# A hybrid encoder layer on eight cores: the depthwise convolution as banded products over four token phases

**Trace summary.** One profiled execution on the slowest core, in us unless ns is written; L12 is line 12 of the kernel. 1 busy time (PEld: TensorE's weight loads), 2 busy tenths in 40 slices (PEclk: granted clock), 3 DMA queues, 4 the chain that ended last, 5 costly groups with the idle time before them and its releaser, 6 DMA issues.

```text
span 2387.7 us, 50090 instructions; the slowest of 8 cores (2372.1 to 2387.7 us)
## 1 busy us (share of the span) xinstructions
PE 1760.8 (74%) x18166; PEld 962.0 (40%) x18166; DVE 1075.6 (45%) x2054; ACT 1439.0 (60%) x1742; POOL 363.4 (15%) x245
## 2 busy tenths in 40 slices
PE   1655555688829585697888978989988889975665
PEld 1444333357616463363333434434434334432222
DVE  2645443513122343205777245665245665245763
ACT  2656555466527465686666667778777778742320
POOL 1223332202044433002000011000002000002000
PEclk9877777689869787758999999999998999987898
DMA  9722320354952341262222631213531212542236
GB/s 226 202 85 85 124 65 27 66 73 55 110 94 73 106 110 43 77 186 76 67 72 76 190 112 51 61 54 89 160 114 49 61 55 76 163 128 72 80 106 194
DMA packets 121520, 233.60 MB, mean 98 GB/s; under 512 B 9600, under 2 KB 65184, under 8 KB 120260
## 3 DMA queue, kind: packets, MB, share of 16 engines
q1 hardware_dynamic: 104052, 185.27, 26.3%
q0 software_dynamic: 17232, 45.13, 10.8%
HBM read 236.16 MB, written 34.09 MB: 113 GB/s over the span
## 4 chain that ended last, share of the span: by engine, by line
PE 46%; DVE 17%; DMA 11%; ACT 10%; issue 7%; POOL 6%; DVEq 1%; SPq 1%; ACTq 0%; POOLq 0%; PEldq 0%; PEld 0%
PE ps L876 11%; PE ps L863 10%; PE ps L1107 10%; PE ps L1129 6%; DMA arena<-x_rot 4%; DMA arena<-w_dn_p 3%; PE ps L915 2%; ACT arena L1765 2%; DMA arena<-w_o_p 2%; ACT arena L1859 2%; PE ps L778 2%; POOL arena L632 2%; DVE arena L1636 1%; DVE arena L1638 1%; ACT arena L2002 1%
## 5 line engine op out<-in xcount | busy, mean ns | idle before, releaser
L1859 ACT ACTIVATE arena<-ps 128x1024 bf16<-128x1024 f32 x1024 | 1011.5, 1027 | 326.7 <-PE ps L863 320.1
L863 PE MATMUL ps<-arena 64*128 64x512 bf16 x2048 | 435.0, 420 | 242.6 <-ACT arena L1859 236.7
L876 PE MATMUL ps<-arena 128*128 128x65 bf16 x8192 | 461.9, 203 | 27.8 <-DVE arena L1352 23.0
L876 PEld LDWEIGHTS ps<-arena 128*128 128x128 bf16 x8192 | 332.3, 102 | 294.0 <-issue 294.0
L1107 PE MATMUL ps<-arena 128*128 128x512 bf16 x1408 | 377.4, 398 | 45.8 <-DVE arena L1638 43.2
L863 PEld LDWEIGHTS ps<-arena 64*128 64x128 bf16 x2048 | 103.0, 94 | 491.5 <-issue 464.0
L1736 ACT ACTIVATE arena<-arena 128x8 f32<-128x8 f32 (+5 forms) x127 | 38.2, 300 | 287.7 <-DVE arena L1187 100.1
L1129 PE MATMUL ps<-arena 128*128 128x512 bf16 x704 | 180.6, 386 | 22.3 <-DVE arena L1672 15.2
L1107 PEld LDWEIGHTS ps<-arena 128*128 128x128 bf16 x1408 | 121.9, 101 | 173.6 <-issue 88.1
L719 POOL DMA_DIRECT2D out<-arena x16 | 8.8, 547 | 1089.4 <-DVE arena L1691 1089.4
L778 PE MATMUL ps<-arena 128*128 128x128 bf16 x512 | 56.2, 308 | 133.8 <-DVE arena L1285 81.3
(11 more groups left out here) (142 smaller groups left out, 1873.9 us busy)
## 6 DMA issues: line engine op xcount, KB each, us to landing
arena<-wup_s SPq DMA_DIRECT2D x220, 256.0 KB, 2.6
arena<-wdn_s SPq DMA_DIRECT2D x176, 256.0 KB, 3.3
arena<-x_rot SPq DMA_DIRECT2D x32, 1024.0 KB, 10.6
wup_s<-w_up_p POOLq DMA_DIRECT2D x4, 2816.0 KB, 70.8
arena<-w_dn_p SPq DMA_DIRECT2D x22, 512.0 KB, 4.3
arena<-w_ada_p POOLq DMA_DIRECT2D x8, 1024.0 KB, 13.0
arena<-x_rot SPq DMA_DIRECT2D x16, 512.0 KB, 3.7
x_s<-arena POOLq DMA_DIRECT2D x16, 512.0 KB, 3.0
```

What stands on the lines that cost most here:

```text
L863: mm = e.matmul(ps[:, 2 * (G % 2) + kv, :], lhsT=kT[hp, kt * 128:(kt + 1) * 128], rhs=qT[hp, qb, :], start=True, stop=True)
L876: mm = e.matmul(ps[:, 4 + kv, j * 65:(j + 1) * 65], lhsT=P[G % NP][:, kv, j * 128:(j + 1) * 128], rhs=Vx[:, kt, kv, :], start=(kt == 0 and ...
L1859: e.activation(out=P[G % NP], in_=ps[:, 2 * (G % 2):2 * (G % 2) + 2, :], func=AF.Exp, scale=0.125).then_inc(S("exp_rdy"), 1)
```

**Timings so far.**

- time, median of 3 runs: 2390.61 us (2390.40 to 2390.84)
- profiled execution, slowest core (5): 2389.55 us, span 2387.7 us
- cores' spans: 2372.1 to 2387.7 us, granted clock 0.860 to 0.877
- busy share of the span: PE 74%, PEld 40%, DVE 45%, ACT 60%, POOL 15%
- instructions: 50090, of them PE 18166, DVE 2054, ACT 1742, POOL 245
- chain of waits, by engine: PE 46%, DVE 17%, DMA 11%, ACT 10%, issue 7%, POOL 6%

**Reference program.**

```
u = adaln_modulate(x, shift1, scale1);  q, k, v, glu = split(u @ w_in)
q = axial_rope(rms_norm(q));  k = axial_rope(rms_norm(k))
attn = rms_norm(gqa_attention(q, k, v))          # 8 query heads, 2 kv heads, 8192 keys
a, g = split(glu);  h = a * sigmoid(g)
h = depthwise_conv(h, conv_dw_w, conv_dw_b)      # 31 taps along the tokens, 512 channels
h = layer_norm(h, conv_ln_g, conv_ln_b)          # over the channels
h = rms_norm(silu(h) @ w_conv_pw2)               # per group of 64 channels
x = layer_norm(ALPHA * x + gate1 * (concat(attn, h) @ w_o))
u = adaln_modulate(x, shift2, scale2)
val, gt = split(depthwise_conv(u @ w_up, ffn_dw_w, ffn_dw_b))   # 3 taps
x = layer_norm(ALPHA * x + gate2 * ((gelu(gt) * val) @ w_down))
```

**Modification.**

- The convolution works on four token phases (token index modulo 4). `Hq` holds for each of 16 groups of 32 channels a 128-row operand, 4 phases by 32 channels, over 520 columns of four tokens each. A banded weight `dg[:, g, s]` of 128x128 couples the four input phases of column n + s to the four output phases of column n, for s = 0 to 8, so that nine matmuls do the 31 taps of 128 columns of 4 tokens, 32 channels at a time. The output of a matmul is four runs of 32 columns, one a phase, in the bank. A block is then four tiles by phase (row q holds tokens 4n + q). Phase A has two ticks, each two channel groups (18 matmuls), for each of four banks: 36 ticks in all, 98 in the job.
- The banded weights are made by four VectorE products over 128x4608 from a table of tap values `ws` (f32, loaded by SyncE after the barrier) and an identity of 32.
- The GLU writes, by two VectorE instructions, a staging buffer `hg` by phase; SyncE then moves it into `Hq` by 16 transfers from SBUF to SBUF for each pair of units (32 partitions by 2 x 128 bf16 each), 32 for the halo. These `shuffle` calls stand in SyncE's loop behind the next loads of x and rope tables and wait for the GLU of the position before.
- The normalisation's gain and shift go to VectorE: two fused instructions a tile in place of one there and two on GpSimd. bn_stats of a block are taken together at the end of A (`conv_stats`).
- The up-weight casts are issued by GpSimd in the projections, behind the k rope of positions 3, 6, 9 and 12.
- In the projections the statistics of p + 2 are taken in position p, between the k and the q rope; their root stands ahead of the q square on ScalarE, the last q root behind `normalise`; the squares and sine products have one buffer in place of two; a flush of transposes moves behind the last quarter's transposes on TensorE.

```diff
+def conv_qs(c):
+    return (2, 3) if c == 4 else (0, 1, 2, 3)
 def conv_ticks(ph, c):
     n = conv_nt(c)
-    return {"A": 4 * n, "B": n + 1, "C": n, ...
+    return {"A": 2 * n, "B": n + 1, "C": n, ...
...
-        Hp = AR.alloc([4, HW], BF16)
+        Hq = AR.alloc([16, HW // 4], BF16)
...
+            def shuffle(q, i):
+                u = GUNIT[(q, i)]
+                if i % 2 == 0 or (q == HALO and i == 1):
+                    return
+                e.wait_ge(S("glu_h"), u + 1)
+                H4 = Hq.rearrange("p (i cc) n -> p i cc n", i=4)
+                for cc in range(4):
+                    for p in range(4):
+                        src = slice(32 * cc, 32 * cc + 32)
+                        dst = slice(32 * p, 32 * p + 32)
...
+                            n0 = 128 * OWNPOS.index(q) + (5 if p == 0 else 4)
+                            e.dma_start(out=H4[dst, i - 1:i + 1, cc, n0:n0 + 128], in_=hg[v % 2][src, :, p, :]).then_inc(S(f"h_mv{v % 2}"), 16)
...
                     load_rope(p + 1)
+                if p >= 1:
+                    for k in GS[p - 1]:
+                        shuffle(*k)
...
+            e.dma_start(out=ws, in_=ws_d).then_inc(S("ws_in"), 16)
...
             for r in range(NRU):
                 rope_pool(r)
+                for i in range(4):
+                    if r == KUNIT[(3, 6, 9, 12)[i]]:
+                        cast_wup(i)
...
-            def affine(c):
...
-                cast_wup(2 * (c - 6))
-                cast_wup(2 * (c - 6) + 1)
...
+                for gg in range(4 * part // parts, 4 * (part + 1) // parts):
+                    g = 4 * k + gg
+                    shifts = range(1, 9) if c == 4 else range(9)
+                    for s in shifts:
+                        n0 = s - 1 if c == 4 else 128 * c + s
+                        mm = e.matmul(ps[:n, bk, :].rearrange("p (q gg c) -> p q gg c", q=4, gg=4)[:, :, gg, :], lhsT=Hq[:, g, n0:n0 + n], rhs=dg[:, g, s, :], start=(s == shifts[0]), stop=(s == 8))
...
+                    mine(e.scalar_tensor_tensor(out=ho[:, 1:4, :], in0=t4[:, 0:3, :], scalar=1.0, in1=p4[:, 0:3, :], op0=ALU.add, op1=ALU.mult))
+                    last = e.scalar_tensor_tensor(out=ho[:, 0, :], in0=t4[:, 3, :], scalar=1.0, in1=p4[:, 3, :], op0=ALU.add, op1=ALU.mult)
...
                 flush_out(sum(1 for x_ in RPOS if x_ < p))
+                if p + 2 < NPOS:
+                    stats(p + 2)
                 for k in QS[p]:
                     r = QUNIT[k]
                     rope_kg(r)
+                    if k == QS[p][0] and p + 2 < NPOS:
+                        offset(p + 2)
...
-                if p + 3 < NPOS:
-                    stats(p + 3)
...
-            for i in range(4):
-                for j in range(31):
-                    dd = e.tensor_scalar_mul(out=dg[:, i, j, :], in0=ident, scalar1=vcol(V_DW + 31 * i + j))
-                dd.then_inc(S("dg_rdy"), 1)
+            for k in range(4):
+                e.tensor_tensor(out=dg[:, 4 * k:4 * k + 4, :, :].rearrange("p g s (q c) -> p (g s q) c", c=32),
+                                in0=ws[:, 144 * k:144 * (k + 1)].unsqueeze(2).broadcast_to([128, 144, 32]),
+                                in1=ws[:, 576:608].unsqueeze(1).broadcast_to([128, 144, 32]), op=ALU.mult).then_inc(S("dg_rdy"), 1)
...
             def conv_zn(c):
                 e.wait_ge(S("cv_rs"), c + 1)
+                for q in conv_qs(c):
+                    mine(e.scalar_tensor_tensor(out=hc[:n, q, :], in0=hc[:n, q, :], scalar=cmv[:n, q, 0:1], in1=cbc[:n, 0, :], op0=ALU.subtract, op1=ALU.mult))
+                wait_mine()
+                for q in conv_qs(c):
+                    e.scalar_tensor_tensor(out=hc[:n, q, :], in0=hc[:n, q, :], scalar=crs[:n, q:q + 1], in1=cbc[:n, 1, :], op0=ALU.mult, op1=ALU.add).then_inc(S("cv_b"), 1)
```

More of the change, by code:

```diff
@@ L112, in number_uses @@
         elif ph == "A":
-            for t in range(n):
-                put("cv", c, t)
+            for k in range(4):
+                put("cv", c, k)
         elif ph == "B":
@@ L213, in build_program @@
         uT_all = AR.alloc([3, 8, 512], BF16)
-        r_sq = [AR.alloc([8, 64], F32) for _ in range(2)]
+        r_sq = AR.alloc([8, 64], F32)
+        r_t2 = AR.alloc([8, 64], F32)
         r_kg = [AR.alloc([8, 64], F32) for _ in range(2)]
@@ L223, in build_program @@
         r_t1 = [AR.alloc([8, 64], F32) for _ in range(2)]
-        r_t2 = [AR.alloc([8, 64], F32) for _ in range(2)]
         r_ms = [AR.alloc([8], F32) for _ in range(2)]
@@ L228, in build_program @@
         hx = AR.alloc([32], F32)
+        hg = [AR.alloc([2, 4, 128], BF16) for _ in range(2)]
+        hgx = AR.alloc([4, 4, 8], BF16)
         st6 = AR.alloc([4, 2, 6], F32)
@@ L377, in build_program @@
         TBANK = (0, 1, 7, 0)
+        NGP = len(GU) // 2
+        HMV = [[256 * sum(1 for x_ in range(v) if x_ % 2 == b and GU[2 * x_][0] != HALO) for b in range(2)] for v in range(NGP + 1)]
         def uT(p):
@@ L843, in prog_pe @@
                     stage_Q(q, t)
-                flush_X(sum(1 for x_ in RPOS if x_ < p))
                 if p + 1 < NPOS:
                     stage_T(p + 1, (3,))
+                flush_X(sum(1 for x_ in RPOS if x_ < p))
                 for (q, i) in GS[p]:
@@ L1296, in prog_dve @@
             uT_evac(0)
-            stats(2)
-            offset(2)
             no = [0]
@@ L1388, in conv_evac, with conv_stats @@
                 e.wait_ge(S(f"bk{u % 2}"), u // 2 + 1)
-                mine(e.bn_stats(out=c6[:n], in_=hc[:n, row, :]))
+            def conv_stats(c):
+                n = conv_rows(c)
+                for q in conv_qs(c):
+                    mine(e.bn_stats(out=c6[:n, q, :], in_=hc[:n, q, :]))
                 wait_mine()
-                e.bn_aggr(out=cmv[:n, row, :], in_=c6[:n]).then_inc(S("cv_mv"), 1)
-                e.wait_ge(S("cv_mv"), i + 1)
+                for q in conv_qs(c):
+                    ag = e.bn_aggr(out=cmv[:n, q, :], in_=c6[:n, q, :])
+                    if q < 3:
+                        mine(ag)
+                ag.then_inc(S("cv_mv"), 1)
+                wait_mine()
+                e.wait_ge(S("cv_mv"), c + 1)
@@ L2118 @@
     vcommon[:, V_EPS] = EPS
-    for i in range(4):
-        vcommon[:, V_DW + 31 * i:V_DW + 31 * (i + 1)] = dw_w[:, i * 128:(i + 1) * 128].T
+    ws = np.zeros((4, 32, 16, 9, 4), f32)
+    for p in range(4):
+        for s in range(9):
+            for q in range(4):
+                j = 4 * s + p - q - 2
+                if 0 <= j < 31:
+                    ws[p, :, :, s, q] = dw_w[j].reshape(16, 32).T
+    common["ws"] = np.concatenate([ws.reshape(128, 576), np.tile(np.eye(32, dtype=f32), (4, 1))], axis=1)
     in_maps = []
```

269 lines of the change are left out of this document (147 added, 122 removed).

**Outcome.** The edit saved 3.1% of the run time.

The changed kernel takes 2315.1 us (median of 4 runs, 2313.28 to 2321.68) against 2390.73 (4 runs): ratio 0.9686, 95% interval 0.9665 to 0.9707. That is 75.6 us less. The forecast was 133 less (2257); the time lies in the range of 2205 to 2330, and 5 us beyond the 2310 at which the forecast's own range ended. The profiled execution took 2316.19 us, its slowest core a span of 2314.5.

What follows compares the result with a forecast made beforehand. Engines waiting for each other in program order bound the first window, a chain round TensorE, ScalarE and VectorE the projections. 2389.55 - 114 (window) - 20 (projections) = 2255.55, as a median 2257 us; range 2205 to 2330, the forecast's own 2215 to 2310.

Steps and rivals of the forecast that it cites:

- The casts in the projections: Projections: three of the four moved casts meet a load of x; 4 us each taken, 11 in all.
- half rate and a price of 0: Projections: by the queue rule, an x load beside a cast runs at half rate, lands within 25 us, costs nothing; not followed.
- the term was -31: Projections without the casts' cost: statistics, position 0, GLU writes and late loads together -31 us.
- -7, +3 and -28: Projections, statistics one position back: seven position pairs -7 us, position 0 +3, three late x loads -28.
- SyncE's moves: Projections: 16 moves after each GLU pair at 0.38 us an issue take 6 us, hidden with 8 us left.
- The rival in which this queue binds: Projections: SyncE's queue becomes the bound, deciding from 1.95 us an issue; 2439 us at 2.3; chance 0.06.
- The window: First attention window, first scores to stage end: 530 us before, 416 after, 114 us less.
- rsqrts: First window, ScalarE's waits before five rsqrts: 35 us before plus 12 for whole-block statistics, 47; bounds 35 and 55.
- A ticks: First window, conv phase: 36 ticks of 2.70 us plus 3 for the halo, 100 us.
- the rival had them bind: First window: conv chain ends near 380 us, GpSimd's folds set the window, -150 us; 2209 us in all; chance 0.07.
- The 10 us taken for a lower clock: First window: some four A ticks at half clock, 2.7 us more each; 10 us taken, bounds 0 and 60.
- some 10 by the prediction's estimate: First window: by the shared-port rule, 26 affine operations beside folds add some 10 us to VectorE, making the sum 424.

Runs made afterwards that it cites:

- e6: The kernel before with only the convolution norm's affine moved from GpSimd to VectorE: 2323.5 us.
- e2: The changed kernel with its four up-weight casts put back into the attention window, as in the kernel before: 2271.7 us.
- e7: The kernel before with only the projections' statistics one position later, in the change's order of VectorE, ScalarE and TensorE: 2354.8 us.
- e5: The kernel before with only its four up-weight casts moved into the projections, behind positions 3, 6, 9 and 12: 2379.6 us.
- e3: The changed kernel with SyncE's GLU moves issued one loop pass later, behind the next x load: 2296.5 us.
- e4: The changed kernel with ScalarE's last convolution evacuation written to contiguous columns by phase, giving another token order: 2299.3 us.
- e9: The changed kernel with its four casts behind positions 2, 6, 10 and 15 instead of 3, 6, 9 and 12: 2262.6 us.
- e10: e9 with the interleave of the four phases done by TensorE's writes to PSUM instead of ScalarE's strided evacuation: 2253.2 us.

**Why the prediction was right and where it was wrong.**

The table gives the change as two chains, each with one part added at a time. Window: before 532.8; affine (e6) -67.6; bands (e2) -23.2; casts taken out (after) -10.7. Projections: before 445.4; statistics later (e7) -40.5; GLU, moves and single buffers (e2) +10.3; casts put in (after) +49.9. Another order gives other shares, as e5 shows.

**The casts in the projections: the step that failed.** The bounds were 0 and 11 us for each of three loads that meet a cast, 4 taken, +11 in all. Measured: 49.9, some 17 for each of the three, beyond the upper bound. That three casts meet a load was right; the price was not. The prediction does not say where its 11 come from. Measured, a load caught by a cast lands 3 to 7 us after the cast has, which is 25 to 36 us after its own issue instead of 6 to 10. VectorE needs it 10 to 15 us after that issue (the first stall: 161.7 - 18.3 - 128.9 = 14.5).

The Trainium skill (DMA: Bandwidth & Descriptors, "Queues, rings and completion order") has each engine take turns between queues, packet by packet. From it the prediction made half rate and a price of 0, and set the rule aside because the load of rows 9 "had nearly no turn". The trace agrees with turns by packet: 112 packets of the cast stand beside 96 of SyncE's queue. Half rate does not follow, as turns of packets are not turns of bytes. e5, which has no moves, shows the same with packets of 2 KB on average; the DMA view of 362 to 377 us there, inside its fourth cast:

```profile
q0 software_dynamic: 80, 1.80, 94.6%
q1 hardware_dynamic: 78, 0.16, 4.0%
```

A cast is 143 packets and a load of x, at 4 KB each, 512. One for one, about a quarter of the load can pass before the cast is over, even with nothing ahead of it in the queue (an estimate from these views). The kernel before had the row for this: from 23 to 37 us, when GpSimd's loads of weights run beside SyncE's of rope tables, its DMA view has 144 packets of each queue, with 2.10 and 0.57 MB.

**The rest of the projections: right by two errors.** Without the casts the term was -31; e2 shows -30.2. Inside it the statistics gave 40.5 instead of 32 (-7, +3 and -28): the five shorter waits for x, 6.6 us together, which the prediction did not count, went too. And the GLU's two writes cost not 1 us but 1193 - 689 = 504 ns in each of 16 units, 8 us; they read every fourth column and are two instructions for one, and no run parts these.

**SyncE's moves: size wrong, verdict nearly right.** 0.38 us an issue was taken, 0.65 to 0.70 was measured (16 in 10.38 to 11.26 us with no cast beside them, 15.69 and 21.71 with one), so 8 us of cover became about 3. It still held without casts (e2: no wait). The rival in which this queue binds (from 1.95 us an issue) did not come; but the moves are what drove two of the loads into casts (e3).

**The window: 101.5 of 114.** Tanh waits 12.9 + 2.0 = 15 (forecast 15); diagonals 18 (17); a chunk of 18 occupies 563.40 - 562.29 = 1.11 us (1.06); rsqrts 34 instead of 47. A ticks take 2.88 us instead of 2.70 (four from 562.29 to the chunk at 573.80), 6 us over 36. TensorE's timeline answers the earlier trace rows:

```profile
562.29 1.17 PE L961 MATMUL ps<-arena 128*128 128x128 bf16 x18
563.40 0.39 PE L900 MATMUL ps<-arena 64*128 64x512 bf16 x2
...
564.65 1.17 PE L961 MATMUL ps<-arena 128*128 128x128 bf16 x18
...
573.80 1.17 PE L961 MATMUL ps<-arena 128*128 128x128 bf16 x18
```

The folds end 375 us after the first score (forecast 378). In e2 they end 443 us after it, late by the casts, and bind; the rival had them bind because the convolution would be quick. The term left out is the evacuation into every fourth column, priced like any other at 0.32 us on top of the exps: 1.32 to 1.39 us instead of 0.60, and e4 puts it at 11.1 us. Without it the window is 420.2. That this is near 416 is in part luck: the rsqrts took 13 us less than forecast, the A ticks 6 more, and some 10 us that remain are in no term. The 10 us taken for a lower clock are not to be seen in the mean clock of the stretch (0.82 before, 0.81 after).

**VectorE beside the folds.** The affine's operations took 978 and 912 ns on average, against 690 alone: 36 x 0.25 us = 9 us more; how much of it lies on the path no run separated. The Trainium skill's rule of the shared port pair (SBUF — State Buffer, "SBUF: two separate sides") would add some 10 by the prediction's estimate. The trace agrees with it on the instructions: a group of four takes 2.74 us, and 5.73 where a fold of 2.34 us falls into it. VectorE's timeline, then GpSimd's:

```profile
653.70 2.74 DVE L1479 SCALAR_TENSOR_TENSOR arena<-arena 128x512 f32<-128x512 f32 x4 [0.18 <-DVE arena L1515]
656.54 5.73 DVE L1482 SCALAR_TENSOR_TENSOR arena<-arena 128x512 f32<-128x512 f32 x4
```

```profile
657.86 2.34 POOL L682 TENSOR_TENSOR arena<-arena 128x1024 f32<-128x1024 f32 x1 [3.75 <-DMA arena<-w_o_p]
```

**The split.** The forecast put 69 us of the window on the affine (67.6 measured) and most of the rest on the bands. These brought 23.2 less 10.3 for their GLU and moves.

**What to carry to other kernels.**

A transfer moved to where engines are "free" must be set against every latency-bound load that is issued while it runs: look at the packet sizes of both queues, and at what stands ahead of the load in its own, not at bytes or at queue counts, and place the transfer where no such load is in flight or due (e9). A layout that makes one engine's work cheaper sends the bill to whoever writes or reads the interleave; let TensorE's PSUM writes do it (e10), not ScalarE's or VectorE's 2-byte writes. Time parts alone and in order: by the stretches the casts' move gains 15 us on the kernel before and loses 39 as the last part of the change.

**What the runs showed of the hardware.**

- Two queues with work sent about one packet each in turn: 112 beside 96 in 23 us (after), 80 beside 78 in 15 us (e5), 144 beside 144 in 14 us (before), though the software queue's packets had 15 to 22 KB and SyncE's 0.2 to 4 KB. A cast of 2.9 MB so kept a load of x for 25 to 36 us instead of 6 to 10.
- ScalarE, 512 bf16 columns out of PSUM: 0.60 us side by side, 1.32 to 1.39 us into every fourth column.
- VectorE, 512 columns: 689 ns side by side; 825 ns for 384 read at every fourth column; 2508 ns written as bf16, each next column 256 bytes on.
- TensorE writing every fourth f32 column of a PSUM bank is cheap here: 64 such products with the identity take 343 ns each, and the window is 11.5 us shorter than with ScalarE's strided writes (e10 against e9).
- A 16 KB move between partitions holds SyncE 0.65 to 0.70 us on average, the issue of a load of x some 0.4 us.
